# Second layer of an eight-core encoder: rotary tables read in the first feed-forward, keys and queries rotated from PSUM, key scales in diagonal matrices, and a new order of weight pieces

**Trace summary.** How to read it: one execution, slowest core, us unless ns; L and a number is a source line. 1 busy time by engine, 2 the same in 40 slices (tenths; PEclk the granted TensorE clock), 3 DMA queues, 4 the chain that set the end, 5 groups by cost and what they waited for, 6 DMA issues and landing times.

```text
span 894.9 us, 14744 instructions; the slowest of 8 cores (886.2 to 894.9 us)
## 1 busy us (share of the span) xinstructions
PE 845.1 (94%) x6244; PEld 805.9 (90%) x6244; DVE 416.3 (47%) x688; ACT 351.0 (39%) x533; POOL 324.7 (36%) x200
## 2 busy tenths in 40 slices
PE   7999999789999999999999999999999597879997
PEld 6999899689899999999999999999999587658886
DVE  4434476776625432222222222003122687679896
ACT  5541322545532332222222222222232345458884
POOL 2532443433334344444444443444432555030000
PEclk9998999889999999999999999999999889899999
DMA  8611222200013222333223332222332340869993
GB/s 234 182 60 60 71 57 86 71 24 1 2 49 117 72 74 92 94 96 92 79 90 94 95 89 89 89 84 89 90 104 82 110 141 8 310 221 320 340 322 149
DMA packets 29260, 101.34 MB, mean 113 GB/s; under 512 B 3362, under 2 KB 3490, under 8 KB 29196
## 3 DMA queue, kind: packets, MB, share of 16 engines
q1 hardware_dynamic: 28656, 99.46, 34.9%
q10 hardware_dynamic: 540, 0.96, 0.3%
HBM read 99.88 MB, written 0.52 MB: 112 GB/s over the span
## 4 chain that ended last, share of the span: by engine, by line
PE 68%; DVE 8%; ACT 2%; DMA 2%; issue 1%; POOL 1%; POOLq 0%; ACTq 0%; DVEq 0%
PE PS L433 22%; PE PS L435 22%; PE PS L434 22%; DMA head_gains<-in_head_gains 2%; DVE stat L1564 1%; POOL lo_ring L1465 1%; DVE lo_ring L1587 1%; PE PS L726 1%; DVE stat L1563 1%; DVE stat L1565 0%; ACT hi_ring L1083 0%; DVE q_lo L1714 0%; DVE stat L1784 0%; DVE q_rope L1709 0%; PE PS L943 0%
## 5 line engine op out<-in xcount | busy, mean ns | idle before, releaser
L1459 POOL TENSOR_TENSOR lo_ring<-raw_ring,hi_ring 128x1024 fp32r<-128x1024 f32 (+1 forms) x101 | 244.2, 2419 | 345.1 <-ACT hi_ring L1083 345.1
L433 PE MATMUL PS<-x_hi,lo_ring 128*128 128x264 f32 x992 | 287.4, 290 | 5.2 <-DVE x_lo L1575 2.3
L1083 ACT ACTIVATE hi_ring<-raw_ring 128x1024 fp32r<-128x1024 f32 (+1 forms) x136 | 141.4, 1041 | 379.2 <-PE PS L435 361.6
L435 PE MATMUL PS<-x_hi,hi_ring 128*128 128x264 f32 x992 | 284.1, 286 | 0.0
L434 PE MATMUL PS<-x_lo,hi_ring 128*128 128x264 f32 x992 | 283.8, 286 | 0.0
L433 PEld LDWEIGHTS PS<-x_hi,lo_ring 128*128 128x128 f32 x992 | 188.8, 190 | 7.6 <-DVE x_lo L1575 4.2
L434 PEld LDWEIGHTS PS<-x_lo,hi_ring 128*128 128x128 f32 x992 | 189.6, 191 | 0.1
L435 PEld LDWEIGHTS PS<-x_hi,hi_ring 128*128 128x128 f32 x992 | 189.4, 191 | 0.0
L434 PE MATMUL PS<-u_lo,hi_ring 128*128 128x264 f32 x352 | 100.2, 285 | 0.0
L435 PE MATMUL PS<-u_hi,hi_ring 128*128 128x264 f32 x352 | 99.9, 284 | 0.0
L433 PE MATMUL PS<-u_hi,lo_ring 128*128 128x264 f32 x352 | 99.8, 283 | 0.0
(11 more groups left out here) (276 smaller groups left out, 1521.6 us busy)
## 6 DMA issues: line engine op xcount, KB each, us to landing
raw_ring<-in_weights SPq DMA_DIRECT2D x126, 512.0 KB, 4.1
late_hi<-in_weights SPq DMA_DIRECT2D x24, 512.0 KB, 8.7
late_lo<-in_weights SPq DMA_DIRECT2D x24, 512.0 KB, 9.8
raw_ring<-in_weights SPq DMA_DIRECT2D x12, 384.0 KB, 3.2
hT<-in_hT SPq DMA_DIRECT2D x8, 264.0 KB, 7.4
key_table<-in_key_rope ACTq DMA_DIRECT2D x1, 530.0 KB
y<-y_out SPq DMA_DIRECT2D x2, 256.0 KB, 2.0
line<-in_line_rope SPq DMA_DIRECT2D x1, 264.0 KB, 11.3
```

The costliest lines, as they stand in the source:

```text
L433: T.matmul(out, a_lo, b_hi, start=first, stop=False)
L435: return T.matmul(out, a_hi, b_hi, start=False, stop=last)
L1083: A.activation(parts_of(n)[0], raw_of(n), ACT.Copy).then_inc(w_rounded, 1)
L1459: G.tensor_tensor(parts_of(n)[1], raw_of(n), parts_of(n)[0].bitcast(F32), ALU.subtract).then_inc(w_split, 1)
```

**Old kernel.**

| | before |
|---|---|
| device time, median of 3 runs | 905.39 us (905.12 to 905.69) |
| profiled execution, its own time | 896.81 us |
| its span on the slowest core | 894.9 us (cores 886.2 to 894.9) |
| TensorE matmul, weight load | 845.1 us (94%), 805.9 us (90%) |
| VectorE, ScalarE, GpSimd busy | 416.3, 351.0, 324.7 us |
| DMA | 101.34 MB, mean 113 GB/s |
| TensorE busy in 690-700, 700-710, 710-720, 720-730, 730-740 us | 10.00, 5.68, 4.37, 10.00, 8.90 us |
| granted clock in the same stretches | 1.00, 1.00, 0.51, 0.98, 1.00 |
| TensorE busy in 740-760, 760-780 us | 15.42, 15.67 us |

**Computes.**

```python
def rms_norm(x, g):
    y = x * lax.rsqrt(jnp.mean(x * x, axis=-1, keepdims=True) + RMS_EPS)
    return y * g

def rotate(x, ang):                       # x: halves x1, x2
    return jnp.concatenate([x1 * cos - x2 * sin, x2 * cos + x1 * sin], axis=-1)

def gqa_axial_mixer(h, w_qkv, q_g, k_g, w_out):     # second layer; D_MODEL 1024
    qkv = h @ w_qkv                                 # 8 query heads, 2 key heads, 2 value heads of 128
    q, k = rms_norm(q, q_g), rms_norm(k, k_g)       # per head
    q = jnp.concatenate([rotate(q[..., :64], ang_r), rotate(q[..., 64:], ang_c)], axis=-1)
    k = jnp.concatenate([rotate(k[..., :64], ang_r), rotate(k[..., 64:], ang_c)], axis=-1)
    o = dense_bidir_attention(q, k, v)              # 16 meta tokens and 512 tokens
    return o.reshape(b, n_total, 1024) @ w_out

def trunk(...):
    for l in range(2):                              # layer 0: latent attention and convolution
        h = h + mixer_l(rms_norm(h, mix_norm_g[l]))
        h = h + swiglu(rms_norm(h, ffn_norm_g[l]))  # hidden 2816
    return h[:, 16:]
```

**Modification.** The three tables of the second layer (cosines and sines for the keys, for the own queries, and the head gains) now lie where the feed-forward's SiLU values were, and their loads are issued after the second of eight chunks of the down projection instead of after the last. The rotary tables have four rows (cos, sin, cos, sin), and GpSimd multiplies the head gains into them during the down projection. VectorE rotates the keys directly from PSUM, without the norm; the norm of all five tiles is computed in one go; ScalarE makes ten diagonal matrices of the key scales from the identity, and TensorE turns the keys by multiplying with them in place of a transpose. The queries are rotated by VectorE from PSUM, and no longer by GpSimd. Pieces come in the order keys, first half of the first queries, values, second half of the first queries, other queries, and TensorE does the first value tile between the two halves. Which engine makes which low half changes with it. Not shown: the tables on the host get their added rows, and two semaphores are added and one dropped.

```diff
@@ -115,7 +115,8 @@
     pieces += [("down0", m, i) for m in range(KC) for i in range(3)]
-    pieces += [("k1", i) for i in range(2)] + [("v1", i) for i in range(2)] + [("q1", b, i) for b in range(2) for i in range(4)]
+    pieces += [("k1", i) for i in range(2)] + [("q1", 0, i) for i in range(2)] + [("v1", i) for i in range(2)]
+    pieces += [("q1", 0, i) for i in range(2, 4)] + [("q1", 1, i) for i in range(4)]
     pieces += [("out1", k) for k in range(KC)]
@@ -299,15 +300,17 @@
         h1 = in_u("h1", [D])
-        head_gains = in_u("head_gains", [2, HD])
-        key_table, own_table = in_u("key_table", [2, NT * HD]), in_u("own_table", [2, GROUP1 * HD // 2])
+        diagonals = in_u("diagonals", [KV_HEADS1 * NT, TW])
         rope_tmp_at = u_top[0]
         rope_tmp = in_u("rope_tmp", [4, NT * HD])
         pT1_hi, pT1_lo = in_u("pT1_hi", [NT, GROUP1 * OWN], F32R), in_u("pT1_lo", [NT, GROUP1 * OWN], F32R)
-        own_tmp = over("own_tmp", [4, GROUP1 * HD // 2], F32, "E", NT * GROUP1 * OWN)
+
+        key_table, own_table, head_gains = (over(name, shape, F32, "E", silu_at + at) for name, shape, at in (
+            ("key_table", [4, NT * HD], 0), ("own_table", [4, HD // 2], 4 * NT * HD), ("head_gains", [2, HD], 4 * NT * HD + 2 * HD)))
 
         pT1_hi = [pT1_hi, over("pT1_hi_second", [NT, GROUP1 * OWN], F32R, "E", 0)]
         pT1_lo = [pT1_lo, over("pT1_lo_second", [NT, GROUP1 * OWN], F32R, "U", rope_tmp_at)]
+        own_tmp = over("own_tmp", [4, GROUP1 * HD // 2], F32, "E", NT * GROUP1 * OWN)
 
@@ -359,7 +362,7 @@
             if n <= N_LATE:
-                return n in (0, *range(N_Q1, N_Q1 + 4), N_Q1 + 7)
+                return n in (0, N_Q1, N_Q1 + 1, N_Q1 + 4, N_Q1 + 5, N_Q1 + 9)
             return n > N_LATE + 1 and n not in (NUMBER[("up1", 0, 0)], NUMBER[("up1", 0, 1)])
@@ -894,11 +898,13 @@
                 pe.wait_ge(h_tok_ready, 1)
+                pe.wait_ge(diagonal, 1)
                 for hd in range(KV_HEADS1):
                     for j, (t0, n) in enumerate(TILES):
                         b = 2 * hd
                         out = PS[:, b, t0:t0 + n] if t0 < ROW_CUT else PS[:, b + 1, t0 - ROW_CUT:t0 - ROW_CUT + n]
-                        last = T.transpose(out, k_tok[0:n, j * 256 + hd * HD:j * 256 + (hd + 1) * HD], ident[0:n, 0:n])
+                        last = T.matmul(out, k_tok[0:n, j * 256 + hd * HD:j * 256 + (hd + 1) * HD], diagonals[0:n, hd * NT + j, 0:n],
+                                        start=True, stop=True)
                     last.then_inc(turned1, 1)
@@ -916,8 +922,9 @@
                 make_keys1(j)
-            make_queries1(0)
+            make_queries1(0, range(2))
             make_values1(0, range(KC))
+            make_queries1(0, range(2, 4))
             make_values1(1, range(KC))
@@ -1278,16 +1285,15 @@
                 for i in range(3):
-                    if not of_values(down0 + 3 * m + i + AHEAD):
-                        round_piece(down0 + 3 * m + i + AHEAD)
+                    round_piece(down0 + 3 * m + i + AHEAD)
                 if m:
                     next_x(m - 1)
+                if m == 1:
+                    act.wait_ge(u_split, FC)
+                    act.dma_start(head_gains[:, :, :].rearrange("p w n -> p (w n)"), head_gains_in).then_inc(l1_in, 16)
+                    act.dma_start(own_table[:, :, :].rearrange("p c n -> p (c n)"), own_rope).then_inc(l1_in, 16)
+                    act.dma_start(key_table[0:TW, :, :].rearrange("p c n -> p (c n)"), key_rope).then_inc(l1_in, 16)
             next_x(KC - 1)
-
-
-            act.dma_start(key_table[0:TW, :, :].rearrange("p c n -> p (c n)"), key_rope).then_inc(l1_in, 16)
-            act.dma_start(own_table[:, :, :].rearrange("p c n -> p (c n)"), own_rope).then_inc(l1_in, 16)
-            act.dma_start(head_gains[:, :, :].rearrange("p w n -> p (w n)"), head_gains_in).then_inc(l1_in, 16)
 
@@ -1328,6 +1334,7 @@
             q1, v1, out1 = N_Q1, N_V1, N_LATE
+            round_piece(q1 + 1)
             act.wait_ge(h_tok_turned, 1)
@@ -1335,18 +1342,25 @@
                 square_keys1(j)
-            for n in (q1, q1 + 1, q1 + 2):
-                round_piece(n)
             for j in (3, 4):
                 square_keys1(j)
-            for n in range(q1 + 3, q1 + 7):
+            round_piece(q1 + 4)
+            round_piece(q1 + 5)
+            act.wait_ge(r1_ready, 1)
+            for hd in range(KV_HEADS1):
+                for j, (_, size) in enumerate(TILES):
+                    last = A.activation(diagonals[0:size, hd * NT + j, 0:size], ident[0:size, 0:size], ACT.Copy,
+                                        scale=k1_scale[0:size, hd * NT + j:hd * NT + j + 1])
+            last.then_inc(diagonal, 1)
+            for n in range(q1 + 6, q1 + 8):
                 round_piece(n)
             drain_q(0)
-            round_piece(q1 + 7)
             for j in range(2):
                 round_values1(j)
             for hd in range(KV_HEADS1):
                 round_keys1(hd)
+            for n in range(q1 + 8, q1 + 10):
+                round_piece(n)
 
@@ -1503,29 +1517,20 @@
 
-            def rotate_queries1(b):
-
-                x1, x2 = (q_tok[:, 512 * b:512 * (b + 1)].rearrange("p (g w f) -> p g w f", w=2, f=32)[:, :, w, :] for w in range(2))
-                cos, sin = (own_table[:, c, :].rearrange("p (g f) -> p g f", f=32) for c in range(2))
-                t = [own_tmp[:, k, :].rearrange("p (g f) -> p g f", f=32) for k in range(4)]
-                pool.wait_ge(q1_drained, b + 1)
-                if b:
-                    pool.wait_ge(q1_roped, b)
-                G.tensor_tensor(t[0], x1, cos, ALU.mult)
-                G.tensor_tensor(t[1], x2, sin, ALU.mult)
-                G.tensor_tensor(t[2], x2, cos, ALU.mult)
-                G.tensor_tensor(t[3], x1, sin, ALU.mult).then_inc(q1_turning, 1)
-                pool.wait_ge(q1_turning, b + 1)
-                G.tensor_tensor(x1, t[0], t[1], ALU.subtract)
-                G.tensor_tensor(x2, t[2], t[3], ALU.add).then_inc(q1_roped, 1)
-
-            for n in range(out0 + AHEAD, N_V1):
+            for n in range(out0 + AHEAD, N_Q1):
                 split_piece(n)
-            for n in (N_V1, N_V1 + 1, N_Q1 + 4, N_Q1 + 5, N_Q1 + 6):
+                if n == N_Q1 - 8:
+                    pool.wait_ge(l1_in, 16 * 3)
+                    for row, which in enumerate((0, 1, 1, 0)):
+                        for table, head, groups in ((key_table, 1, NT * KV_HEADS1), (own_table, 0, 1)):
+                            of = table[:, row, :].rearrange("p (g a f) -> p g a f", g=groups, a=2)
+                            gains = head_gains[:, head, :].rearrange("p (a w f) -> p a w f", a=2, w=2)[:, :, which, :].unsqueeze(1)
+                            rows = TW if groups > 1 else P
+                            last = G.tensor_tensor(of[0:rows], of[0:rows], gains[0:rows].broadcast_to([rows, groups, 2, 32]), ALU.mult)
+                    last.then_inc(gained, 1)
+            for n in (N_V1, N_V1 + 1, N_Q1 + 6, N_Q1 + 7, N_Q1 + 8):
                 for i in range(4):
                     split_quarter(n, i)
-            pool.wait_ge(l1_in, 16 * 3)
-            rotate_queries1(0)
             for i in range(4):
@@ -1534,8 +1539,6 @@
                 G.tensor_tensor(probs1[:, b, :], probs1[:, b, :], sums[:, b:b + 1].broadcast_to([P, LEN]), ALU.mult).then_inc(normalised1, 1)
-                if n == 1:
-                    rotate_queries1(1)
                 if 2 <= n < 6:
@@ -1883,49 +1886,62 @@
 
-            dve.wait_ge(l1_in, 16 * 3)
-
-            def rotate(xs, table, rows):
+            dve.wait_ge(gained, 1)
+
+            def rotate_part(xs, tables, rows, tmp):
 
                 x1, x2 = (xs.rearrange("p (g w f) -> p g w f", w=2, f=32)[:, :, w, :] for w in range(2))
-                cos, sin = (m.rearrange("p (g f) -> p g f", f=32) for m in table)
-                t = [rope_tmp[0:rows, k, 0:xs.shape[1] // 2].rearrange("p (g f) -> p g f", f=32) for k in range(4)]
-                V.tensor_tensor(t[0], x1, cos, ALU.mult)
-                V.tensor_tensor(t[1], x2, sin, ALU.mult)
-                V.tensor_tensor(t[2], x2, cos, ALU.mult)
-                link(V.tensor_tensor(t[3], x1, sin, ALU.mult))
-                V.tensor_tensor(x1, t[0], t[1], ALU.subtract)
-                link(V.tensor_tensor(x2, t[2], t[3], ALU.add))
-
-
-            def by_tile(a, groups, first, behind):
-                return tok(a)[:, 0:groups * NT].rearrange("p (g j) -> p g j", g=groups)[:, :, first:behind]
-
-            def norm_keys1(first, behind):
-
+                g1_cos, g2_sin, g2_cos, g1_sin = tables
+                V.tensor_tensor(tmp[0], x1, g1_cos, ALU.mult)
+                V.tensor_tensor(tmp[1], x2, g2_sin, ALU.mult)
+                V.tensor_tensor(tmp[2], x2, g2_cos, ALU.mult)
+                return V.tensor_tensor(tmp[3], x1, g1_sin, ALU.mult)
+
+            def join_parts(xs, tmp):
```

(93 more changed lines are left out.)

**Forecast.** TensorE was taken to carry the chain in both feed-forwards, with GpSimd's query splits the limit once the 9.9 us wait went. 905.4 - 7.5 (second query half earlier) + 1 (lost in attention) = 898.9 us, range 895.8 to 902.5.

**Outcome.** The edit saved 1.3% of the run time.

| | before | after |
|---|---|---|
| device time, median of 4 runs each | 905.25 us (904.76 to 905.69) | 893.76 us (893.06 to 895.33) |
| ratio, 95% interval | | 0.9871 (0.9851 to 0.9892) |
| profiled execution, its own time; span of the slowest core | 896.81; 894.9 us | 893.65; 891.8 us |
| VectorE, ScalarE, GpSimd busy | 416.3, 351.0, 324.7 us | 411.1, 353.6, 323.1 us |

What follows compares the result with a forecast made beforehand.

Steps and rivals of the forecast that it cites:

- The 9.9 us wait nearly goes, the first low half is ready early: TensorE's wait for VectorE's low half: first low half at 708.3 us, so nearly all of the 9.9 us should go.
- A late load is what made VectorE late, beside the norm and the rotation: VectorE ahead of the splits: stood 3.07 us for the head gains' load, then norm, gain products, first rotation; splits from 714.35 us.
- The value tile between the two halves of the first queries covers the wait for the third piece: TensorE before the awaited low half: first value tile, 24 half-width products, gives it about 2.8 us of work.
- GpSimd then limits, so that the second query half ends at about 726 us, 7 to 8 us earlier: Query pieces: GpSimd splits at 3.5 us each, TensorE uses one in 1.4 us; waits of 2 to 3 us return.
- Attention loses 1 us, since VectorE takes over the second rotation at about 4 us: Attention: VectorE's second rotation takes about 4 us for 0.7, scales behind it speed up; about 1 us lost.
- Turning the keys by a real product costs up to 1 us: Key turning on the way to the second query half: a real product may cost 1 us.
- The gains on GpSimd fit its idle time, and the gain reaches the end: Feed-forward: gains, about 8 us, fit GpSimd's idle 3 us a piece; last-stage weight loads follow freed buffers, so gain reaches end.

**Why the prediction was off.**

The prediction was 898.9 us, range 895.8 to 902.5; measured were 893.76 us, for 905.25 before (ratio 0.9871, 0.9851 to 0.9892). The direction was right and the size too small: the last term of the sum, 1 us lost in attention, had the wrong sign.

The *stretch* below runs from VectorE's last add of the first down projection to the second feed-forward's first input, as the median of the eight cores of one profiled execution.

**The main cause of the gain** is VectorE's key path. Before, TensorE waited 9.9 us for the low half of a query piece because VectorE had first waited for the tables, then normed, scaled and rotated keys; only then it split. Rotating the keys from PSUM ahead of the norm, and putting the scale into the product that turns them, took that work out of the way: with early tables and this key path alone, the stretch fell from 99.6 to 93.5 us, 6.1 of the 9 to 10 us that the whole change gives (89.6 and 90.7 us in two profiles). Taking just this key path back out of the changed kernel lengthened it to 95.6 us, and TensorE stood 5.3 us before turning the keys. The second cause is the query rotation: with the same early tables and key path, rotating both query halves on VectorE in place of GpSimd took the stretch on from 93.5 to 89.6 us, and TensorE's waits for GpSimd's rotated queries (two, 2.4 us together on core 0) went.

**Step by step.**

- *The 9.9 us wait nearly goes, the first low half is ready early.* Right, and near in time partly by luck. The first low half was forecast 22.1 us behind the last add (708.3 - 686.24; the terms given for it add up to 11.6 us, which from 696 us would be 707.6); the splits began 20.4 us behind it and the first ended by about 21.6. The first rotation took 3.5 us for the 5.5 assumed, but VectorE then stood 1.87 us for the squares of the last keys, which no term had. The clock in that hole, 0.51 before, stayed at 1.00.
- *A late load is what made VectorE late, beside the norm and the rotation.* The load was the smaller part: with the early tables alone the stretch lost 1.5 us of 99.6, although VectorE's wait for the load had been 3.07 us. VectorE and GpSimd then worked at the same time, and GpSimd's two pieces took 8.87 us for 7.07.
- *The value tile between the two halves of the first queries covers the wait for the third piece.* It does, but it brings nothing that can be told from zero: with the old order of pieces the stretch was 89.56 us. TensorE then waited 1.5 us for the third piece and 2.1 us for the last one; in the new order it waited 2.8 us for the last one alone. The prediction put no gain of its own on the order.
- *GpSimd then limits, so that the second query half ends at about 726 us, 7 to 8 us earlier.* Nearly right in time, not in the limit: 6.7 us earlier (47.65 to 40.91 us behind the last add; 42.06 in a second profile; the forecast was 39.8). GpSimd took 3.0 and 2.8 us a piece, for the 3.5 us assumed, and TensorE waited 1.3 us for it; the wait of 2.8 us that came back was for VectorE, whose queue without a gap held the last piece.
- *Attention loses 1 us, since VectorE takes over the second rotation at about 4 us.* This is the step that failed. From the squares of the second query half to the second feed-forward's input the kernel took 51.8 us before and 48.7 us after (medians of the differences core by core; 49.0 in a second profile of the changed kernel): about 3 us gained. The rotation was mis-sized: its six operations, four of which read PSUM, took 2.1 us in all for the 4 us assumed, and GpSimd was mostly idle beside them; the scales behind them took 2.5 us for 5.2, and TensorE's wait of 1.2 us for GpSimd's rotated queries went. From the first scores' maximum to the end of the stretch it is 49.9 us before, 47.6 us after, and 50.0 us with GpSimd rotating the second half again, so 2.3 us are the rotation's. The other 1.1 us come ahead of it: that maximum starts 1.0 us after the squares for 2.1 us before, when TensorE waited 1.1 us for the low half of the queries (the slowest core), a wait that is gone after.
- *Turning the keys by a real product costs up to 1 us.* Less: the products with the ten diagonals took 2.37 us (20 instructions in the trace), ten transposes in their place 2.02 us.
- *The gains on GpSimd fit its idle time, and the gain reaches the end.* Right: they took 7.7 us, for about 8 assumed; TensorE is busy throughout 600-680 us in both, and at full clock the part behind the stretch takes 108.9 us with and without the change.

**The sum again.** With the measured terms, 905.4 - 6.7 - 3.1 = 895.6 us. That leaves 1.8 us. In the first two profiles the slowest core began the stretch at 686.24 us before and, of two equal ones, at 683.41 us after: 2.8 us lie ahead of the stretch, where the change does nothing but load the tables and multiply the gains; why the slowest core comes later before the change was not tested. In executions in which every core had at least 0.96 of its clock, the same surplus shows: 894.8 us before (median of eight) and 883.6 and 881.93 us after on one chip, 12 us. Early tables and key path alone took 886.6 us (median of four) there, 8 of the 12. I do not know the core clocks of the timed executions of 905 us; of the four of the changed kernel, each had four to eight cores at 0.956 to 0.968. On the chip of the executions just compared, the kernel before took 892.6 to 897.8 us with no core under 0.96, and 901.2 to 918.4 us otherwise, so those of 905 us are likely of the latter kind, as those of after with its 0.81 are.

**VectorE beside GpSimd.** The traces show which operations suffer. Joining two tiles in SBUF, 106x128, took 0.84 us in the changed kernel while GpSimd split a piece (706.76 us, inside 706.72 to 712.69) and 0.29 us with early tables alone, when GpSimd stood idle. A product of PSUM with a table of the same size took 0.28 us in the middle of GpSimd's splits (694.89 us, inside 688.71 to 696.27).

```profile
712.85 0.29 DVE L1899 TENSOR_TENSOR k_tok<-rope_tmp 106x128 f32<-106x128 f32 x1
```

The Trainium skill, page "SBUF — State Buffer", section "SBUF: two separate sides", says that a VectorE operation with two SBUF inputs and a GpSimd operation that reads SBUF exclude one another, whichever starts first; the traces agree with the slowing, 0.84 against 0.29 us, and do not tell which of the two began first. The operation on the integer scales, which has one tensor as its input, was slow as well (0.59 and 0.66 us for 0.17); the same section names the two-port mode of VectorE beside it, and no run here tells whether that was the reason.

**What to carry to other kernels.**

Before costing an operation that moves from one engine to another, look at where its inputs lie and at who works beside it: here six rotation operations, four of which read PSUM, took VectorE 2.1 us, where GpSimd had needed about 4.3 us from SBUF (0.7 us from one start to the next), and VectorE's scale operations, no longer beside GpSimd's rotation, took 2.5 us for 5.2. A scale that is known late can be left out of a rotation, which is linear, and be folded into the matmul that has to turn the tile anyway, so that the late norm no longer stands in the way. Where an engine's queue is late for several reasons, removing the named wait alone gives back less than its length (3.07 us of wait, 1.5 us gained).

**What the runs showed that I had not expected.**

The granted clock differed by pairs of neighbouring cores. In an execution of the kernel before, cores 6 and 7 had 0.952 and spans of 903 us beside 886 to 892 us on the six others; in one of the changed kernel, cores 2 and 3 had 0.949 and 0.953 and spans of 895 us beside 878 to 880 us. In the profile of after all eight cores worked at 0.81 from 800 us to the end, which made the last part 119.4 us for 108.9. The stretch of the changed kernel also had two forms: the second query half was squared 40.9 us or 42.1 us behind the last add, by core; cores that reached the stretch late mostly had the shorter one (not all: one that began it at 680.47 us had it, one at 681.04 us did not). I have no cause for it. The low clock was not equally frequent: two or more cores had under 0.96 in 6 of 38 executions of the kernel before, but in 15 of 29 of the kernels with the new key path (7 of 11, 6 of 10, 2 of 4 and 0 of 4), 0 of 10 with early tables alone and 3 of 10 with the norm back ahead of the rotation. The chips and the numbers of executions differ, so that the change makes it likelier is not shown; if it does, part of the gain is lost again.
